# The last quad of a down projection as seven products, and three gate groups that share each chunk

**Profiler page.** How to read it: one execution, slowest core, us unless ns; L and a number is a source line. 1 busy time by engine, 2 the same in 40 slices (tenths; PEclk the granted TensorE clock), 3 DMA queues, 4 the chain that set the end, 5 groups by cost and what they waited for, 6 DMA issues and landing times.

```text
span 2804.6 us, 44409 instructions; the slowest of 8 cores (2802.4 to 2804.6 us)
## 1 busy us (share of the span) xinstructions
PE 2753.7 (98%) x12856; PEld 1244.1 (44%) x12856; DVE 1978.7 (71%) x3120; ACT 1340.0 (48%) x2090; POOL 1011.1 (36%) x895
## 2 busy tenths in 40 slices
PE   7999999999999999999999999999999999999997
PEld 2444444444444444444444444444444444444443
DVE  5687676876668757777677876677665777668766
ACT  2366263643446534463534643456352563436625
POOL 2134362343213435234321343423441234443343
PEclk9999999999999999999999999999999999999999
DMA  9456774678536776457875577546776357844565
GB/s 199 65 151 191 140 121 83 166 203 149 61 62 172 203 136 90 105 168 206 143 117 120 167 202 143 69 113 173 205 103 75 90 169 212 137 56 128 174 173 98
DMA packets 436071, 388.31 MB, mean 138 GB/s; under 512 B 12288, under 2 KB 422016, under 8 KB 435840
## 3 DMA queue, kind: packets, MB, share of 16 engines
q1 hardware_dynamic: 293040, 303.16, 38.2%
q0 software_dynamic: 142800, 82.32, 24.2%
HBM read 459.36 MB, written 8.39 MB: 167 GB/s over the span
## 4 chain that ended last, share of the span: by engine, by line
PE 94%; DMA 2%; ACT 1%; DVE 1%; issue 1%; POOL 0%; SPq 0%; DVEq 0%; POOLq 0%; ACTq 0%
PE ps L622 54%; PE ps L484 34%; PE ps L639 4%; PE ps L501 1%; DMA stg<-conv_w_in 1%; DMA wbuf<-conv_w_in 1%; DVE hn L1088 1%; PE ps L594 1%; ACT tmp L1058 0%; ACT ps L846 0%; ACT hT L817 0%; DVE tmp L1467 0%; ACT ps L854 0%; DVE act L1097 0%; ACT L1058 0%
## 5 line engine op out<-in xcount | busy, mean ns | idle before, releaser
L484 PE MATMUL ps<-hn,wbuf 128*128 128x512 bf16 x3056 | 687.0, 380 | 9.7 <-POOL wbuf L1508 3.1
L622 PE MATMUL ps<-hn,wbuf 128*128 128x512 bf16 x2560 | 619.2, 379 | 0.0
L622 PE MATMUL ps<-hT,wbuf 128*128 128x512 bf16 x1920 | 479.6, 379 | 0.1
L484 PEld LDWEIGHTS ps<-hn,wbuf 128*128 128x128 bf16 x3056 | 297.7, 98 | 369.7 <-issue 22.9
L622 PEld LDWEIGHTS ps<-hn,wbuf 128*128 128x128 bf16 x2560 | 250.4, 98 | 302.3 <-issue 0.5
L889 ACT ACTIVATE wbuf<-stg 128x1024 bf16<-128x1024 f32 x352 | 352.8, 1050 | 0.0
L817 ACT ACTIVATE hT<-h 128x512 f32<-128x512 f32 (+1 forms) x352 | 217.7, 627 | 242.4 <-DVE h L1151 89.6
L622 PE MATMUL ps<-act,wbuf 128*128 128x512 bf16 x1496 | 333.3, 379 | 0.0
L1579 POOL TENSOR_TENSOR wbuf<-wbuf 128x512 bf16<-128x512 bf16 x160 | 191.2, 1195 | 370.2 <-DVE wbuf L1142 368.9
L969 ACT ACTIVATE tmp<-ps 128x512 f32<-128x512 f32 x352 | 200.7, 597 | 199.9 <-DVE act L1348 98.0
L1508 POOL CAST wbuf<-stg 128x1024 bf16<-128x1024 f32 x198 | 208.3, 1075 | 223.5 <-PE ps L622 116.8
(11 more groups left out here) (99 smaller groups left out, 2972.0 us busy)
## 6 DMA issues: line engine op xcount, KB each, us to landing
stg<-ffn_w_gate SPq DMA_DIRECT2D x176, 512.0 KB, 6.3
stg<-ffn_w_up SPq DMA_DIRECT2D x176, 512.0 KB, 7.7
stg<-ffn_w_down SPq DMA_DIRECT2D x160, 512.0 KB, 6.2
wbuf<-conv_w_in POOLq DMA_DIRECT2D x45, 512.0 KB, 13.4
wbuf<-ple_w_gate POOLq DMA_DIRECT2D x32, 512.0 KB, 15.3
wbuf<-sg_w_in POOLq DMA_DIRECT2D x32, 512.0 KB, 16.2
aT<-xT SPq DMA_DIRECT2D x16, 512.0 KB, 10.2
wbuf<-conv_w_out POOLq DMA_DIRECT2D x16, 512.0 KB, 9.9
```

The source lines that it names most:

```text
L484: i = pe.matmul(ps[:, bank, 0:TT], lhs(k), rhs(k), start=(k == 0), stop=(k == n - 1))
L622: i = pe.matmul(ps[:, bank, 0:TT], lhs[:, k, :], rhs[:, k, :], start=(p in ("P1", "P5", "P8") and k == 0), stop=(k == n - 1), skip_group_c ...
```

**Old kernel.**

| | before |
|---|---|
| time, median of 3 runs (lowest to highest) | 2805.82 us (2805.66 to 2808.27) |
| profiled execution: its own time / its span | 2806.2 us / 2804.6 us |
| spans of the eight cores | 2802.4 to 2804.6 us |
| TensorE matmul busy | 2753.7 us (98%), 12856 matmuls |
| VectorE / ScalarE / GpSimd busy | 1978.7 (71%) / 1340.0 (48%) / 1011.1 us (36%) |
| chain that ended last, by engine | TensorE 94%, DMA 2%, ScalarE 1%, VectorE 1% |

**Reference program.**

```python
D_MODEL, SEQ, DEPTH, D_FF, PLE_DIM = 1024, 2048, 4, 2816, 256

def swiglu_ffn(h, w_gate, w_up, w_down):
    return (jax.nn.silu(h @ w_gate) * (h @ w_up)) @ w_down

for i in range(DEPTH):
    ...
    h = h + swiglu_ffn(rms_norm(h, ffn_norm[i]), ffn_w_gate[i], ffn_w_up[i], ffn_w_down[i])
    gate = jax.nn.sigmoid(rms_norm(h, ple_norm[i]) @ ple_w_gate[i])   # (B, S, D)
    h = h + gate * (p[i] @ ple_w_proj[i])                             # p[i]: (B, S, 256)
return rms_norm(h, final_norm)
```

**Patch.** The last quad gets P1, P7, P2, P6, P4, P5, P3, in six banks; VectorE adds the single products to h in parts (`part`, counted by the semaphore `hpart`) where it had put sums back into PSUM. Of the eight chunks of the first half, four are normalised ahead of the last addition to the second half and four after it. The first three gate groups (dc 0 to 2 of the first half) go chunk by chunk, three matmuls for each chunk; the second half's statistics stand after the fifth chunk, and the first two or three small projections after the three groups instead of within the last quad. ScalarE does one small sigmoid (`warm_sigmoid`) right behind the second half's `rstd_of`. The projection's weights are loaded after the first two blocks of gate weights.

```diff
-DOWN_LAST = ("P1", "P8", "P2", "P9", "P5", "P6", "P7", "P3")
+DOWN_LAST = ("P1", "P7", "P2", "P6", "P4", "P5", "P3")
...
             for dp in range(4):
+                if dp == 2:
+                    add_plain(("pp", b, L), ple_w_proj[L].rearrange("(kc p) n -> p kc n", p=128), 2, D, 5, before)
                 add_plain(("pg", b, L, dp), wv[:, :, dp * 256:(dp + 1) * 256], KC, 256, 6 + dp, before)
...
+        LAST_BANK = {"P1": 3, "P2": 3, "P6": 4, "P7": 5, "P4": 5, "P5": 2, "P3": 1}
...
-                        if q == 3 and p == "P5":
-                            for term in ("sum", 6, 7):
-                                norm_stat(norm, 0, term)
-                        if q == 3 and p == "P6":
-                            for dc in range(2 if at_turn(b, L) else 3):
-                                p_proj(b, L, 0, dc)
...
+            def last_quad(b, L, views):
+                norm = ("ple", b, L)
+                n, _ = unit_of(("down", b, L, 3))
+                for p in DOWN_LAST:
+                    if p in ("P1", "P7", "P5", "P3"):
+                        free(LAST_BANK[p])
...
+                    if p == "P4":
+                        w.wait_ge(*at.when("hpart", b, L, "22+P7"))
+                    product(LAST_BANK[p], p, views[LHS[p]], ARHS[p], FP, ("down", b, L, 3, p),
+                            first=("P1", "P7", "P5", "P3"))
+                    if p == "P5":
+                        for term in ("sum", 6, 7):
+                            norm_stat(norm, 0, term)
...
             def ple(b, L):
                 norm = after_ple(b, L)
...
+                for kc in range(KC):
+                    w.wait_ge(*at.when("hn", ("ple", b, L), 0, kc))
+                    for dc in range(3):
+                        blk = plain_view(("pg", b, L, dc // 2), KC, 256)
+                        i = pe.matmul(ps[:, G_BANK[dc], 0:TT], blk[:, kc, dc % 2 * 128:(dc % 2 + 1) * 128],
+                                      hn[:, kc, tl(0)], start=(kc == 0), stop=(kc == KC - 1), skip_group_check=True)
...
+                    if kc == 4:
+                        for term in ("sum", 6, 7):
+                            norm_stat(("ple", b, L), 1, term)
+                n_banks = 2 if at_turn(b, L) else 3
+                for dc in range(n_banks):
+                    p_proj(b, L, 0, dc)
+                for n in range(3, 2 * KC):
...
+            def warm_sigmoid():
+
+                sc.activation(out=warm[:], in_=epsr[:, 0:1], func=AF.Sigmoid).then_inc(*at.inc("warm", warms[0]))
+                warms[0] += 1
+
             def ple(b, L):
                 rstd_of(("ple", b, L), 1)
+                warm_sigmoid()
...
                         squares((4, 5))
-                        add(0, 0, base, "P2")
-                        down_sums(b, L, 3, ("S4",))
-                        add(1, 0, 0, "P9")
-                        apply(("ple", b, L), 0, range(2), h, h_key)
-                        seed_c()
-                        apply(("ple", b, L), 0, range(2, KC), h, h_key)
-                        add22()
-                        add(0, 1, base + 2, "P3")
+                        part(1, 1, 5, "P7", "22+P7")
+                        add(0, 0, 3, "P2")
+                        w.wait_ge(*at.when("hpart", b, L, "22+P7"))
+                        part(1, 0, 4, "P6", "21+U")
+                        part(1, 1, 4, "P6", "22+U")
+                        part(0, 1, 4, "P6", "12+U")
+                        w.wait_ge(*at.when("hpart", b, L, "21+U"))
+                        add(1, 0, 5, "P4")
+                        w.wait_ge(*at.when("hpart", b, L, "22+U"))
+                        add(1, 1, 2, "P5")
+                        w.wait_ge(*at.when("hpart", b, L, "12+U"))
+                        part(0, 1, 2, "P5", "12+U+P5")
+                        apply(("ple", b, L), 0, range(4), h, h_key)
+                        w.wait_ge(*at.when("hpart", b, L, "12+U+P5"))
+                        add(0, 1, 1, "P3")
+                        apply(("ple", b, L), 0, range(4, KC), h, h_key)
```

More of the change, by code:

```diff
@@ L169 @@
 SEM_NAMES = (["const", "smalls", "rt", "gain", "wst", "cast", "gcast", "s12", "s34", "pland", "full", "sq", "xsq", "acc", "pacc", "ln", "rstd", "warm",
-              "hn", "hT", "h", "hp", "act", "aT", "seedB", "p5", "seedC", "c22", "x22", "tc", "z", "tap0", "y1", "y2",
+              "hn", "hT", "h", "hpart", "hp", "act", "aT", "seedB", "p5", "seedC", "c22", "x22", "tc", "z", "tap0", "y1", "y2",
               "silu", "zpad", "zhalo", "zin", "rtdone", "bns", "mv", "negmu", "lnr0", "lnr1", "lnr2", "vhat", "vg", "gate", "pm"] +
@@ L350, in add_ple @@
             before = ("down", b, L, 2, "P4")
-            add_plain(("pp", b, L), ple_w_proj[L].rearrange("(kc p) n -> p kc n", p=128), 2, D, 5, before)
             wv = wview(ple_w_gate[L])
             for dp in range(4):
+                if dp == 2:
+                    add_plain(("pp", b, L), ple_w_proj[L].rearrange("(kc p) n -> p kc n", p=128), 2, D, 5, before)
                 add_plain(("pg", b, L, dp), wv[:, :, dp * 256:(dp + 1) * 256], KC, 256, 6 + dp, before)
@@ L399, in down_views @@
                     "A22": a[:, :, 1, 128:256], "S1": s[0], "S2": s[1], "S3": s[2], "S4": a[:, :, 0, 128:256]}
-        LHS = {"P1": "A11", "P2": "A12", "P3": "S4", "P4": "A22", "P5": "S1", "P6": "S2", "P7": "S3",
-               "P8": "A21", "P9": "A22"}
+        LHS = {"P1": "A11", "P2": "A12", "P3": "S4", "P4": "A22", "P5": "S1", "P6": "S2", "P7": "S3"}
         BANK = {"P1": 0, "P2": 0, "P6": 1, "P7": 1, "P4": 1, "P5": 2, "P3": 2}
+        LAST_BANK = {"P1": 3, "P2": 3, "P6": 4, "P7": 5, "P4": 5, "P5": 2, "P3": 1}
         HRHS = {"P1": hn[:, 0:4, tl(0)], "P2": hn[:, 4:8, tl(0)], "P3": hn[:, 4:8, tl(1)], "P4": hn[:, 0:4, tl(1)],
@@ L407, in build_program @@
         ARHS = {"P1": actp[:, :, 0, tl(0)], "P2": actp[:, :, 1, tl(0)], "P3": actp[:, :, 1, tl(1)],
-                "P4": actp[:, :, 0, tl(1)], "P5": aT[:, 0], "P6": aT[:, 1], "P7": aT[:, 2],
-                "P8": actp[:, :, 0, tl(0)], "P9": actp[:, :, 1, tl(0)]}
+                "P4": actp[:, :, 0, tl(1)], "P5": aT[:, 0], "P6": aT[:, 1], "P7": aT[:, 2]}
         G_BANK = (3, 4, 5)
@@ L616, in sg, with product @@
                 out_proj(b, L, lambda t: ("u", b, L, KC - 1, t))
-            def product(bank, p, lhs, rhs, n, key, k_wait=None):
+            def product(bank, p, lhs, rhs, n, key, k_wait=None, first=("P1", "P5")):
                 for k in range(n):
@@ L622, in product @@
                     i = pe.matmul(ps[:, bank, 0:TT], lhs[:, k, :], rhs[:, k, :],
-                                  start=(p in ("P1", "P5", "P8") and k == 0), stop=(k == n - 1), skip_group_check=True)
+                                  start=(p in first and k == 0), stop=(k == n - 1), skip_group_check=True)
                 i.then_inc(*at.inc("full", *key))
@@ L714, in down @@
                     base = 3 * (q % 2)
-                    for p in (DOWN_LAST if q == 3 else DOWN_ORDER):
-                        bank = 0 if p in ("P8", "P9") else base + BANK[p]
-                        if p in ("P1", "P5", "P8"):
+                    if q == 3:
+                        last_quad(b, L, views)
+                        continue
+                    for p in DOWN_ORDER:
+                        bank = base + BANK[p]
+                        if p in ("P1", "P5"):
                             free(bank)
-                        if p in ("P1", "P2"):
+                        if p == "P1":
                             w.wait_ge(*at.when("cast", n, 5))
@@ L732, in down @@
                                 ready[p] if q == 0 else None)
-                        if q == 3 and p == "P5":
-                            for term in ("sum", 6, 7):
-                                norm_stat(norm, 0, term)
-                        if q == 3 and p == "P6":
-                            for dc in range(2 if at_turn(b, L) else 3):
-                                p_proj(b, L, 0, dc)
                     reader[base] = (("h", "down", b, L, q, "11"),)
-                    reader[base + 1] = (("h", "down", b, L, q, "22"),) + (
-                        (("h", "down", b, L, q, "21"),) if q < 3 else ())
+                    reader[base + 1] = (("h", "down", b, L, q, "22"), ("h", "down", b, L, q, "21"))
                     reader[base + 2] = (("h", "down", b, L, q, "12"),)
+            def last_quad(b, L, views):
[4 more added lines that the diff above has]
+                        free(LAST_BANK[p])
+                    if p == "P1":
+                        w.wait_ge(*at.when("cast", n, 5))
+                    if p in ("P6", "P2"):
+                        w.wait_ge(*at.when("seedB", b, L, "down", 3))
+                    if p in ("P5", "P6", "P7", "P3"):
+                        w.wait_ge(*at.when("s12", n, "S%d" % {"P5": 1, "P6": 2, "P7": 3, "P3": 4}[p]))
+                    if p == "P4":
[5 more added lines that the diff above has]
+                            norm_stat(norm, 0, term)
```

(62 more changed lines are left out.)

**After the run.** The kernel now needs 0.52% less time.

| | before | changed |
|---|---|---|
| time, median of all five executions | 2806.91 us | 2792.55 us |
| median without disturbed executions | 2806.91 us (five) | 2791.86 us (four) |
| ratio to before, 95% interval | 1 | 0.9948 [0.9935, 0.996] |
| profiled execution: its own time / its span | 2806.2 / 2804.6 us | 2792.87 / 2791.3 us |
| spans of the eight cores | 2802.4 to 2804.6 us | 2786.8 to 2791.3 us |

In some executions the cores of one die or of both ran at a lower granted clock whatever the kernel; the second row, the ratio and the times of the experiments leave those out, and the third experiment, which had no execution free of that, is judged by its cores 4 to 7 alone.

What follows compares the result with a forecast made beforehand. TensorE, nearly gapless around the change, was taken to bound the kernel. The sum was 2805.8 - 19.0 (matmuls) - 11 (waits) + 12.4 (lost cover) = 2788.2 us; predicted 2788 us, 2780 to 2797 in eight cases of ten.

Steps and rivals of the forecast that it cites:

- three terms: Over eight passes: 19.0 us off for 88 matmuls fewer, 11 us of TensorE waits back, 12.4 us added for lost cover.
- the lost cover: Behind the last quad: late normalised chunks cost 0.95 us, the late first sigmoid about 0.6; 12.4 us in eight passes.
- I count 11 us back: TensorE's waits for VectorE's gate product (7.7 us) and statistics (5.9 us) should mostly go with the new order: 11 us.
- The sigmoid's table loaded ahead: Ahead of the first gate: preloading the sigmoid table takes 1.28 us out of its way.
- The way to end slower: Gates wait for the whole normalisation chain, 10.2 us against 5.4 of cover: 38 us, time 2825 us; slower given 0.05.

Runs made afterwards that it cites:

- the third experiment: The changed kernel with its first three gate groups one after the other, eight matmuls each; cores 4 to 7 took 2815.9 to 2820.0 us.

**Why the prediction was right, and where its sum was wrong.**

The forecast of 2788 us (range 2780 to 2797) holds against 2792.55 us: two of its three terms were right, and part of what the third got wrong was made good by luck.

**The main cause of the outcome is the eighth product taken out of the last quad.** Eight passes save eleven matmuls each, 88 at 0.2157 us a step: 19.0 us. TensorE runs there without a gap (busy in 18.00 of the 18 us from 325 to 343), and its busy time fell by 19.5 us. With eleven matmuls whose result nobody reads put back into each last quad, at a place where nothing waits, the kernel took 2810.7 us, 18.8 more than the changed one (2791.9) and 4.1 more than the kernel before run beside it (2806.6). Of the 19.0 us the new order gives back 4.8 in stalls; 14.2 remain, and 14.4 to 15.0 were measured.

**The price of the lost cover was forecast well.** The step said that chunks normalised late would cost 0.95 us a pass ahead of and within the three gate groups, and the late first sigmoid 0.6 more, 12.4 us in eight passes. The trace shows 0.29 + 0.61 + 0.50 = 1.40 us in seven passes and 1.83 in the one at the turn from the first block to the second, 11.6 us. The path was right too: counted from the end of P5, the last chunk was forecast at 8.5 us and the end of the three groups at 9.8; they came at 8.37 and 9.77. It is cover: the eleven unread matmuls cost only 11.7 us (2803.6) when they stand between the first half's statistics and the last product, and then the 0.29 and the 0.61 are gone while the 0.50 stays.

**The step that failed is "I count 11 us back".** It took two waits of TensorE, 7.7 us for VectorE's product with the gate (8 times) and 5.9 us for squares (9 times), from a list over the whole span, and placed them in the changed stage because the lines named belong to it. All but one of the seventeen stand 28 us and more behind the last product, at the end of the gate stage and the start of the next mixer; the one, 0.9 us in the pass at the turn, stood in the changed stretch and went. After the change they measured 7.0 and 5.9 us, so 0.7 of the 11 us came from there. What the old order did lose in the changed stretch was 0.65 us in most passes, 6.84 us in all, most of it under no name in that list. The forecast hadn't seen it, and that it was there to be won back is the luck. The error, 11 - 6.84 = 4.2 us, is most of the 4.6 us between forecast and measurement; the forecast also started 1.1 us too low (2805.8 where five executions gave 2806.9), and put the lost cover 0.8 us too high, which works the other way.

**The sigmoid's table loaded ahead was no gain.** The forecast took the 1.28 us of the load out of the way of the first gate. But in the kernel before, TensorE lost only 0.20 us a pass behind that load, at the fourth gate group, which waits for the first sigmoid. In the changed kernel without the preloading the load began 0.16 us behind the exponential, and the fourth gate waited 0.55 in place of 0.50 us: 0.4 us in all. The Trainium skill, page "ScalarE: Activation LUTs", section "What ACT_TABLE_LOAD costs", gives about 1283 ns for the load, and this trace agrees (1.28 us). The same page of the Trainium skill adds a drain of about 1380 ns to each switch; in the kernel before, the load started 0.02 us behind the exponential and the sigmoid 0.01 behind the load, so no such drain shows, and the measured 1.3 us for a switch stands.

**The way to end slower didn't come about because the gate groups share the chunks.** The forecast's slow case, gates waiting for the whole chain, was put at 2825 us. With the three groups one after the other, cores 4 to 7, the undisturbed ones, took 2815.9 to 2820.0 us, 29 more than with sharing. The first group crept along at one matmul for each 0.66 us of VectorE and lost 3.97 us a pass (the forecast's slow case had 4.8), 20.6 us more than the stalls with sharing; the other 8 to 10 us came from a lower granted clock behind it. Sharing is what lets the shorter quad pay; what it would bring with eight products no run shows.

Open is what the changed order of loads costs. In the profiled execution the slowest core (2791.3 us) waited once, 1.9 us, for gate weights to land, another core once for 0.3 us, and six not at all; the weights of the slowest core's wait were the fourth gate block, the last of the five loads in either order. No run with the old order of loads was made.

**What to carry to other kernels.**

A product taken out of an engine that runs without gaps pays its full price in matmuls (19.0 us reckoned here, 18.8 measured), but it is also cover for whatever chain runs behind it: count both, by the step between two starts. When a consumer's operand arrives piece by piece, let several accumulation groups take each piece together, so that a piece feeds as many matmuls as fit into the producer's time for it. And before a wait from a list over the span is put into a sum, look up in a window where it stands: a line's number names the instruction, not the stage that is being changed.

**What the runs showed that had not been expected.**

With the gate groups in turn TensorE issued one 512-column matmul about every 0.66 us for some 5 us, with no gap over 0.9 us, at a granted clock of 0.99; in the 4 us behind that the clock was 0.58 and matmuls came every 0.43 us, though they were then back to back, before it was 1.00 again. Steps of 0.43 us, twice 0.216, are the lower level of 1.2 GHz. The Trainium skill, "TensorE: Matmul & The Clock Gate", Part 1, gives 426.7 and 215.7 ns between matmuls of 512 columns at the two levels, and the 0.43 and 0.216 us of these traces agree. So a slow supply of operands cost 20.6 us by the waiting itself and 8 to 10 us more by the clock behind it. It doesn't always come: on core 4 two of the eight passes had the same spacing and kept the clock, while on cores 5 to 7 none did; what decides it these runs don't show.
